# Rank-16 projection with its two weight parts side by side, and four stage positions moved

**Trace summary.** The page is one execution under the profiler, slowest core; times in us unless marked ns, Lnnn a source line. Parts: engine busy times, 40 slices in busy tenths (PEclk is TensorE's granted clock), DMA queues, the critical chain, the costliest instruction groups (busy, mean ns, idle before and its releaser), DMA issues.

```text
span 1158.5 us, 18518 instructions
## 1 busy us (share of the span) xinstructions
PE 1131.1 (98%) x7359; PEld 1011.1 (87%) x7359; DVE 778.3 (67%) x1061; ACT 507.2 (44%) x647; POOL 109.4 (9%) x172
## 2 busy tenths in 40 slices
PE   6999999999999999999999999999999999999997
PEld 5789999998889997877887888878999999988887
DVE  4789888867887656567763456855868888863322
ACT  6445544454212465555464321234445545442322
POOL 2000000002221032120210024300000000000000
PEclk9899999999999999999999999999999999999999
DMA  9424333337886222121312457642223333332211
GB/s 351 160 83 135 109 109 107 99 108 246 282 284 217 73 74 73 40 73 42 105 37 74 163 174 245 192 145 73 74 73 109 109 109 109 109 123 85 93 64 73
DMA packets 115799, 144.83 MB, mean 125 GB/s; under 512 B 4420, under 2 KB 103136, under 8 KB 115744
## 3 DMA queue, kind: packets, MB, share of 16 engines
q1 hardware_dynamic: 106800, 113.32, 30.1%
q0 software_dynamic: 8704, 30.68, 7.7%
q10 hardware_dynamic: 240, 0.08, 0.0%
HBM read 140.65 MB, written 2.10 MB: 123 GB/s over the span
## 4 chain that ended last, share of the span: by engine, by line
PE 86%; DVE 7%; ACT 4%; issue 1%; DMA 1%; SPq 0%; DVEq 0%; ACTq 0%
PE PS L891 29%; PE PS L643 16%; PE PS L645 16%; PE PS L644 16%; PE PS L1066 1%; PE PS L688 1%; PE PS L690 1%; PE PS L689 1%; DVE ACC L1919 1%; DMA ADA<-in_w_ada_dram 1%; DVE ACC_FIRSTa L1930 1%; PE PS L970 1%; ACT WH L1277 1%; PE PS L805 1%; DVE ACC_FIRSTb L1930 1%
## 5 line engine op out<-in xcount | busy, mean ns | idle before, releaser
L1817 DVE TENSOR_TENSOR WL<-RAW,WH 128x2048 fp32r<-128x2048 f32 (+2 forms) x55 | 120.5, 2190 | 137.5 <-ACT WH L1277 137.3
L643 PE MATMUL PS<-HH,WH 128*128 128x512 f32 (+2 forms) x488 | 186.6, 382 | 4.3 <-DVE HL L1845 3.2
L1277 ACT ACTIVATE WH<-RAW 128x2048 fp32r<-128x2048 f32 (+2 forms) x55 | 100.5, 1828 | 189.8 <-PE PS L645 181.1
L645 PE MATMUL PS<-HH,WL 128*128 128x512 f32 (+2 forms) x488 | 178.3, 365 | 0.0
L644 PE MATMUL PS<-HL,WH 128*128 128x512 f32 (+2 forms) x488 | 177.8, 364 | 0.0
L891 PE MATMUL PS<-HH,WH 128*128 128x256 f32 x576 | 160.5, 279 | 0.7 <-DVE WL L2107 0.6
L891 PE MATMUL PS<-HH,WL 128*128 128x256 f32 x576 | 159.9, 278 | 0.0
L891 PE MATMUL PS<-HL,WH 128*128 128x256 f32 x576 | 159.9, 278 | 0.0
L643 PE MATMUL PS<-UH,WH 128*128 128x512 f32 (+1 forms) x416 | 146.7, 353 | 0.0
L645 PE MATMUL PS<-UH,WL 128*128 128x512 f32 (+1 forms) x416 | 146.3, 352 | 0.0
L644 PE MATMUL PS<-UL,WH 128*128 128x512 f32 (+1 forms) x416 | 145.6, 350 | 0.0
(11 more groups left out here) (345 smaller groups left out, 2219.6 us busy)
## 6 DMA issues: line engine op xcount, KB each, us to landing
RAW<-in_ffn_w_in_dram SPq DMA_DIRECT2D x42, 1024.0 KB, 5.1
ADAW<-in_w_ada_dram POOLq DMA_DIRECT2D x56, 512.0 KB, 6.0
RAW<-in_w_in_mix_dram SPq DMA_DIRECT2D x22, 1024.0 KB, 5.2
RAW<-in_ffn_w_down_dram SPq DMA_DIRECT2D x16, 1024.0 KB, 5.1
ADA<-in_w_ada_dram SPq DMA_DIRECT2D x16, 512.0 KB, 10.5
RAW<-in_ffn_w_down_dram SPq DMA_DIRECT2D x7, 768.0 KB, 5.7
RAW<-in_w_out_dram SPq DMA_DIRECT2D x3, 1024.0 KB, 5.8
XST<-in_x_dram SPq DMA_DIRECT2D x4, 512.0 KB, 5.3
```

The costliest lines, as they stand in the source:

```text
L643: mm(ps, whi, ahi, start=start, stop=False)
L645: return mm(ps, wlo, ahi, start=False, stop=stop)
L1277: A(WH[slot(n)][:, 0:size], RAW[slot(n)][:, 0:size], ACT.Copy).then_inc(unit_hi, 1)
L1817: V.tensor_tensor(WL[s][:, 0:size], RAW[s][:, 0:size], WH[s][:, 0:size].bitcast(F32), ALU.subtract)\
```

**Starting point.**

- median of 3 runs: 1167.45 us (1165.51 to 1167.72)
- profiled execution: 1160.54 us, span 1158.5 us
- mean granted TensorE clock: 0.995
- TensorE busy (matmul): 1131.1 us, 98%
- VectorE busy: 778.3 us, 67%
- ScalarE busy: 507.2 us, 44%
- GpSimd busy: 109.4 us, 9%
- chain that ended last: PE 86%, DVE 7%, ACT 4%, issue 1%, DMA 1%

**Computes.**

```python
proj = h @ w_in_mix[l]                       # columns: hq hf hi hg gq gk gv gg g_low r_hg r_gla
y_hg = hgrn2_branch(hq, hf, hi, hg, ...)     # four heads of 128
y_gla = gla_branch(gq, gk, gv, gg, g_low, w_gk_up[l], b_gk_up[l], gla_norm[l])
# in gla_branch, with GLA_RANK = 16:
gk = gk_low @ w_gk_up + b_gk_up
log_a = jax.nn.log_sigmoid(gk.astype(jnp.float32)) / GLA_NORMALIZER
# in both branches: chunked scores with pairwise decays, times v, then RMSNorm over each head and a gate
```

**Change tried.** The low unit's high and low weights are written next to each other as 32 columns. Each k-block then takes two passes (with the high and with the low part of h) instead of three, and the result has 32 rows, which are the parts' products; the product of both low parts is now among them. `GKW` holds `w_gk_up` twice, so that `gk_up` adds the two sets of rows. Of the stage positions, the third head's sum of squares goes from step 70 to 72, the fourth head's first near scores from 78 to 80, its second from 79 to 81, its third from 81 to 82.

```diff
--- before.py
+++ after.py
@@ -103,7 +103,7 @@
         LBD = sb("LBD", [P, HEADS])
         GT = sb("GT", [P, 2, NC])
         FT = sb("FT", [P, 2, NC])
-        GKW = sb("GKW", [64 + RANK, P])
+        GKW = sb("GKW", [64 + 2 * RANK, P])
 
         H_BYTES = DB * T * 4
         ARENA = 106496
@@ -301,8 +301,8 @@
 
 
 
-        STAGES_AT = [(29, 30, 31, 32, 34, 39), (41, 43, 45, 46, 48, 51), (60, 61, 62, 63, 65, 70),
-                     (78, 79, 81, 84, 86, 89)]
+        STAGES_AT = [(29, 30, 31, 32, 34, 39), (41, 43, 45, 46, 48, 51), (60, 61, 62, 63, 65, 72),
+                     (80, 81, 82, 84, 86, 89)]
         PAIR_AT = [(97, 98, 100, 101, 103, 105, 107, 109, 112), (115, 116, 118, 119, 121, 123, 124, 127, 129)]
         GK_AT = 80
 
@@ -386,6 +386,11 @@
 
         def ada_acc_tile(piece):
             return ACC[(piece - LATE_PIECE) % 2 if piece >= LATE_PIECE else 0]
+
+        def side_by_side(n):
+
+            both = WH[slot(n)][:, 0:2 * DB * RANK].rearrange("p (k c) -> p k c", c=2 * RANK)
+            return both[:, :, 0:RANK], both[:, :, RANK:2 * RANK], both
 
         def mix_banks(j):
             return (2, 3) if j % 2 == 0 else (0, 1)
@@ -659,6 +664,16 @@
                         rows = w.stop - w.start
                         ins = three(PS[0:rows, banks[m], :], whi[:, k, w], wlo[:, k, w], ahi[:, kb0 + k, :],
                                     alo[:, kb0 + k, :], first and k == 0, last and k == nk - 1)
+                ins.then_inc(unit_done, 1)
+
+            def low_unit(n, bank, before):
+
+                pe.wait_ge(unit_lo, n + 1)
+                both = side_by_side(n)[2]
+                for k in range(DB):
+                    before(k)
+                    mm(PS[0:2 * RANK, bank, :], both[:, k, :], HH[:, k, :], start=k == 0, stop=False)
+                    ins = mm(PS[0:2 * RANK, bank, :], both[:, k, :], HL[:, k, :], start=False, stop=k == DB - 1)
                 ins.then_inc(unit_done, 1)
 
             def unit_x(n, value, banks, ahi, alo, kb0=0, nk=DB, first=True, before=None):
@@ -1075,13 +1090,13 @@
 
             def gk_up():
 
-                pe.wait_ge(gkw_in, 32)
+                pe.wait_ge(gkw_in, 64)
                 pe.wait_ge(mix_evac, mix_at["low", 0] + 1)
                 pe.wait_ge(evac_a, 2 * HEADS - 3)
                 pe.wait_ge(rs_ln, HEADS - 1)
                 for th in range(2):
                     for g in range(2):
-                        r = slice(64 * g, 64 * g + RANK)
+                        r = slice(64 * g, 64 * g + 2 * RANK)
                         ins = mm(PS[:, 6 + g, half_t(th)], GKW[r, :], S[r, half_t(th)], start=True, stop=True)
                 ins.then_inc(gk_mm, 1)
 
@@ -1129,8 +1144,10 @@
                 pe.wait_ge(mix_evac, j - 1)
                 if kind in ("vh", "vg"):
                     unit_v(n, mix_banks(j), lambda k: stages_at(8 * j + k))
+                elif kind == "low":
+                    low_unit(n, mix_banks(j)[0], lambda k: stages_at(8 * j + k))
                 else:
-                    unit(n, n + 1, mix_banks(j), HH, HL, width=RANK if kind == "low" else CW, before=lambda k: stages_at(8 * j + k))
+                    unit(n, n + 1, mix_banks(j), HH, HL, before=lambda k: stages_at(8 * j + k))
 
 
             def late_reduce(pair, b):
@@ -1267,14 +1284,19 @@
             for dst, src in small:
                 act.dma_start(dst, src).then_inc(small_in, 16)
             for g in range(2):
-                act.dma_start(GKW[64 * g:64 * g + RANK, :], w_gk_up[0][:, g * P:(g + 1) * P]).then_inc(gkw_in, 16)
+                for part in range(2):
+                    act.dma_start(GKW[64 * g + RANK * part:64 * g + RANK * (part + 1), :], w_gk_up[0][:, g * P:(g + 1) * P])\
+                        .then_inc(gkw_in, 16)
 
             def split_hi(n, raw_val, done_val=None, size=UNIT):
 
                 act.wait_ge(raw_in[slot(n)], raw_val)
                 if done_val is not None:
                     act.wait_ge(unit_done, done_val)
-                A(WH[slot(n)][:, 0:size], RAW[slot(n)][:, 0:size], ACT.Copy).then_inc(unit_hi, 1)
+                if n == N_MIX + mix_at["low", 0]:
+                    A(side_by_side(n)[0], RAW[slot(n)][:, 0:size].rearrange("p (k c) -> p k c", c=RANK), ACT.Copy).then_inc(unit_hi, 1)
+                else:
+                    A(WH[slot(n)][:, 0:size], RAW[slot(n)][:, 0:size], ACT.Copy).then_inc(unit_hi, 1)
 
             def down_size(piece):
                 return (UNIT, UNIT, (FB - 16) * CW)[piece]
@@ -1614,8 +1636,8 @@
                 elif kind == "gg":
                     A(GO[:, HEADS + 2 * half:HEADS + 2 * half + 2, :], ps, ACT.Silu).then_inc(mix_evac, 1)
                 elif kind == "low":
-                    A(S[64:64 + RANK, :], PS[0:RANK, mix_banks(j)[0], :], ACT.Copy)
-                    A(S[0:RANK, :], PS[0:RANK, mix_banks(j)[0], :], ACT.Copy).then_inc(mix_evac, 1)
+                    A(S[64:64 + 2 * RANK, :], PS[0:2 * RANK, mix_banks(j)[0], :], ACT.Copy)
+                    A(S[0:2 * RANK, :], PS[0:2 * RANK, mix_banks(j)[0], :], ACT.Copy).then_inc(mix_evac, 1)
                 elif kind == "gk":
                     A(KGL[:, :, :], ps, ACT.Copy).then_inc(mix_evac, 1)
                 elif kind == "gq":
@@ -1814,6 +1836,11 @@
                     dve.wait_ge(unit_done, done_val)
                 dve.wait_ge(unit_hi, value)
                 s = slot(n)
+                if n == N_MIX + mix_at["low", 0]:
+                    hi, lo, _ = side_by_side(n)
+                    V.tensor_tensor(lo, RAW[s][:, 0:size].rearrange("p (k c) -> p k c", c=RANK), hi.bitcast(F32), ALU.subtract)\
+                        .then_inc(unit_lo, 1)
+                    return
                 V.tensor_tensor(WL[s][:, 0:size], RAW[s][:, 0:size], WH[s][:, 0:size].bitcast(F32), ALU.subtract)\
                     .then_inc(unit_lo, 1)
 
```

**After the run.** Run time went up by 0.63%.

| | before | after |
|---|---|---|
| median of the timed runs | 1167.16 us (4 runs, 1165.51 to 1167.72) | 1173.72 us (4 runs, 1172.56 to 1175.53) |
| ratio | | 1.0063, 95% interval 1.0051 to 1.0075 |
| mean granted TensorE clock, profiled execution | 0.995 | 0.988 |
| TensorE busy | 1131.1 us, 98% | 1137.5 us, 97% |
| span of the profiled execution | 1158.5 us | 1172.6 us |

What follows compares the result with a forecast made beforehand. TensorE, busy for 98% of the span, was taken to set the end. The 1.85 us saved are lost in the wait and roughly 3 us of moved scores added: +3 us, so 1170.4 us, range 1168.3 to 1173.2.

Steps and rivals of the forecast that it cites:

- eight passes of 0.23 us would be saved, 1.85 us, and lost again in a wait: Rank-16 unit on TensorE: 8 of 24 passes removed, 1.85 us saved, all lost waiting for the following unit's low parts.
- the low parts would stay at about 533 us and TensorE would stand still for about 6 us: Start of the following unit: VectorE finishes its low parts at 533.02 us; TensorE, through at about 527.2, idles about 6 us.
- the moved scores would add about 3 us: Fourth head's first two score groups, moved behind the next unit's end, still to do after the wait: roughly 3 us added.
- nothing later would absorb the delay: Stages behind the fourth head's far scores: no later idle time absorbs the 3 us; some slack there would lower the time.
- the pause costs nothing but its length: TensorE's 6 us idle time: the sum counted the 1.85 us lost in it and the moved scores, +3 us, nothing more.
- A fall of the clock: Granted clock falling in TensorE's 6 us pause: would put the time above the forecast; no size or chance of its own.
- the decay chain and the far scores would follow by the same 3 us: Behind the moved scores: the decay chain and the fourth head's far scores come later by the same 3 us.

**Why the prediction was right about the cause and short in the size.**

The main cause of the measured outcome is the move of the fourth head's first two score groups from inside one projection unit to behind the start of the next, a start that VectorE's low parts hold. This leaves TensorE a pause of 5.83 us ahead of that start. Behind it the moved scores add 2.9 us, a granted clock fallen to half adds 3.5 us, and a wait ahead of the fourth head's far scores (the score group that needs the decays) adds 1.4 us. With all four stage positions moved in the kernel of 24 passes, the third head's sum of squares and the fourth head's third score group among them, the whole loss was there (1173.57 us for 1166.34 us); the 16 passes without any move left the time as it was (1166.67 us for 1166.34 us, ratio 1.0008, interval 0.9995 to 1.0021). The changed kernel took 1173.72 us for 1167.16 us.

- **The forecast that eight passes of 0.23 us would be saved, 1.85 us, and lost again in a wait: right.** Counted from the rank-16 unit's first pass, the second pass of the next unit started at 7.02 us for 8.81 us, 1.8 us earlier, and the start of the unit behind it stood at 23.79 us for 23.77 us. With the passes alone changed, the saving went into the waits of the sum of squares (0.76 us for none) and of the scores (1.09 us for 0.23 us). A pass costs the same 0.23 us with 16, 32 or 128 columns of weights in these traces; its 512 moving columns set it, as passes with 256 moving columns and 128 of weights come every 0.12 us. The Trainium skill, "TensorE: Matmul & The Clock Gate", section "Wait — 56ns, not 53.3ns?", puts back-to-back passes of 512 columns at 215.7 ns at full and 426.7 ns at half clock. The traces here show about 0.23 and 0.43 us, so the half-clock figure agrees, and the full-clock figure is some 6% below what these passes took.
- **The forecast that the low parts would stay at about 533 us and TensorE would stand still for about 6 us: right.** The pause was 5.83 us. When the split of that unit, with the copy of the rank-16 result, was put ahead of the fourth head's factors in the lists of ScalarE and VectorE, the unit began at 17.89 us for 23.79 us and the time fell to 1165.05 us, beside 1166.34 us of the kernel before. So this step of the two lists had held the unit. VectorE's part of it came last: it ended at 533.29 us, ScalarE's copy at 528.82 us.
- **The forecast that the moved scores would add about 3 us: right.** With the pause filled by spare passes and the third score group put back by one k-block, which takes away the two effects below, the far scores stood 2.86 us later than before the change. The forecast that nothing later would absorb the delay held up to 800 us: the 7.77 us by which the far scores came later were there unchanged at the last passes with `MH` and `LWH` (803.83 us before, 811.86 us after).
- **The step that failed: that the pause costs nothing but its length.** A fall of the clock was named as something that might come on top, but the sum left it out and the range gave it too little room. During the pause the granted clock went from 1.00 to 0.50 (2.4 to 1.2 GHz), and it stayed there for 7.4 us of resumed work. With 18 spare passes in the pause, the next unit began at the same point, the clock stayed at 1.00, and the far scores came 3.51 us earlier (36.04 us for 39.55 us); the ratio fell from 1.0063 to 1.0034. The Trainium skill, "TensorE: Matmul & The Clock Gate", section "What's actually happening", says that TensorE goes to the lower of two clock levels after idling; the two traces with a pause of 5.83 and of 4.05 us agree, with 0.50 in the records. In the kernel with that unit's split put earlier in the lists the clock fell with no pause over 0.42 us, so idling is not the only thing that can stand ahead of a fall.
- **The second failed step: that the decay chain and the far scores would follow by the same 3 us.** The third score group had moved by one k-block with the position of the far scores unchanged. Behind the third group VectorE copies the scores and makes the decays, and this took about 4 us (545.00 to 549.11 us); the three k-blocks of TensorE that stood there before covered it, the two that were left did not. That was the wait of 1.45 us, a term missing from the sum. With the third group one k-block earlier it was gone, and the far scores came 1.40 us earlier (34.64 us for 36.04 us).

So the sum should have read 2.9 + 3.5 + 1.4 = 7.8 us, where the prediction had +3 us. The distance between the rank-16 unit and the far scores grew by 7.77 us; the measured ratio, 1.0051 to 1.0075, stands for 6.0 to 8.8 us. The forecast of 1170.4 us had the direction and the mechanism of the pause and the moved scores, and is close to what the kernel takes with the clock held and the third group put back: 1169.3 us, beside 1165.95 us of the kernel before.

What stays open is the share of the sum of squares, which was moved by two k-blocks and never alone.

**What to carry to other kernels.**

- Work taken away ahead of a start that another engine holds bought nothing here, and work moved across that start was paid in full. First find what releases the start, and then either move that (here one step in VectorE's and ScalarE's lists) or keep the filler work in front of it.
- Price a new pause of TensorE as its length plus what the clock takes back afterwards. Here a pause of 5.8 us cost 3.5 us more, behind its end. Read the granted clock of the stretches behind every new gap.
- When one stage position moves, count what is left between it and the stages that depend on it through another engine: one k-block (1.4 us) fewer became a wait of 1.45 us.

**What the runs showed of the hardware beyond the forecast.**

- The clock fell within the pause in the changed kernel (0.79 between 530 and 531 us, then 0.50, for a pause that began at 527.6), and only at its end in the kernel with the moves alone (1.00 until 530, then 0.51, for a pause from 526.2 to 530.25). The shorter pause was followed by the longer half-clock stretch of work, 10.0 us for 7.4. From the fall to the rise both clocks stayed at half for the same 10.2 us (530.6 to 540.8, and 530.1 to 540.2); what differs is how much of it fell into the pause, 2.8 us in the changed kernel and 0.2 us in the other.
- In the kernel with the split of that unit put earlier in the lists the clock fell without such a pause. Ahead of the fall stood `gk_up`, whose weights have 32 rows, a wait of 0.42 us and 16 score passes of 64 columns; it stayed at 0.50 for 3.4 us (531.4 to 534.8), in which a pass of 512 columns took 0.43 us. With the pause filled, the same `gk_up` and scores ran at 1.00, behind 18 passes of 512 columns. What told the two apart was not tried.
